# Trainium2 kernel: hybrid decoder layer, tokens turned raw, the norm's factor applied with the modulation, filler products

## The chip, the cores and the metric

The kernel runs on one core of one Trainium2 chip. Its metric is the device time of one execution in microseconds: a median over several runs. Besides these, one execution was recorded by the hardware profiler; all rows below are from it.

## The reference

One decoder layer, batch 1, 1024 tokens, width 1024, all float32. What matters here is its beginning:

```
shift, scale, gate = silu(c) @ w_ada + b_ada
h    = rms_norm(x, norm_gain) * (1 + scale) + shift
proj = h @ w_in        # q | kv | gates | z_attn | u | z_ssm | merge gates, 4376 columns
```

After it come sparse attention in three branches (compressed, selected, sliding window), a diagonal state-space model on the 256 columns `u`, gated projections of both, the output projection `w_out` with the residual, and a final RMS norm. rms_norm(x, gain) is x * rsqrt(mean(x * x) + 1e-6) * gain.

## The kernel before, in words

Each engine has its own program, written out by hand; semaphores tie them together. An instruction waits at the head of its engine's queue, and all behind it waits too.

To come near float32 exactness with TensorE's faster format, a value is kept as two parts, high (rounded) and low (the rest), and a product a·b is made of three: high·high, high·low, low·high. The hidden state h is kept turned (features on partitions, tokens along the row) in `ht_hi` and `ht_lo`, 8 row blocks k of 128 features by 1024 tokens.

The opening stage makes h:

- Loads. SyncE issues the 8 tiles of x (`xs`), block 0 of w_ada (`ada`, 4 transfers), the first weights (`wraw`, the u columns), then blocks 1 to 3 of w_ada, 4 transfers each, then masks and tables. ScalarE's queue issues the identity and the small rows (`prow`). GpSimd's queue issues, once the last tile of x has landed, the state model's B, D and C (`bb`, `dcol`, `cld`).
- Norm. ScalarE squares each tile of x and sums (`junk`, `ss`); VectorE and ScalarE make the factor `rs` for four tiles at a time; `scaled_tokens` on VectorE multiplies the tiles by it, and only then TensorE turns them (64 transposes), ScalarE and VectorE taking turns at copying the results to `xt`.
- Modulation. `modulation_sums(j)` on TensorE multiplies silu(c) with block j of w_ada (8 products, 32 columns of weights each); `modulation_rows(j)` on ScalarE copies the result to `mrow`; `modulation_columns(j)` turns it on TensorE; `modulation(j)` on VectorE makes from it shift (`modc`) and gain times (1 + scale) (`g1`) of features 2j and 2j + 1. Between the sums of block 0 and its columns stand the transposes of `cld`.
- Hidden state. For each k, `h_scaled` (VectorE, tensor_scalar) computes xt * g1 + shift, `h_high` (ScalarE) rounds it, `h_lo` (VectorE) subtracts the rounded from the full.
- First products. `state_input(k, cc)` on TensorE makes the u columns, 6 products of 512 columns for block k and token half cc, into the banks 0 to 3; between them stand the sums and columns of blocks 1 to 3. Sums of block 1 and two waits (high and low part of the first weights) stand ahead of the first.

Then `project` makes the other columns of `proj`, tile by tile, TensorE being the engine with the most to do from here to the end.

The change touches the engine programs for ScalarE (from line 860), VectorE (from line 1243) and TensorE (from line 1787). The queue order around the first products before:

```
modulation_sums(0)
... transposes of cld, into bank 3
modulation_columns(0)
modulation_sums(1)
... waits: high part, low part of the first weights
```

Line numbers of helpers: L1769 is every TensorE product, L1772 every transpose, L849 every ScalarE activation, L1240 every tensor_tensor of VectorE, L648 those of GpSimd.

Of the kernel before, what the change touches and what calls it, by code (L numbers as in the profile page):

```python
# [22 lines left out]
P = 128  # L23
SEQ = 1024
# [3 lines left out]
HALF = 512  # L28
# [198 lines left out]
def build(nc, x, c, w_ada, b_ada, norm_gain, w_in, pe_cmp_k, w_cmp_k1, b_cmp_k1, w_cmp_k2,  # L227
# [6 lines left out]
    def at(name, shape, dt, offset):  # L234
        return nc.alloc_sbuf_tensor_at(name, shape, dt, offset=offset)
# [35 lines left out]

    mrow = [at(f"mrow{s}", [P, 4, P], F, R_W + KT * CW * 4 * 2 + 2048 * s) for s in range(2)]
    junk = at("junk", [P, D_MODEL], F, R_W + KT * CW * 4 * 4)

    top = [R_C]

# [200 lines left out]
               KS_: False, KW_: False}  # L477

    NH = KT + 1
    SUM_BANK = (2, 1, 4, 5)  # L480
    COLUMN_BANK = (0, 6, 7, 6)

    def h_parts(k):
# [40 lines left out]
    with nc.Block() as block:  # L524
# [320 lines left out]
        def _(act):  # L845
# [14 lines left out]
            for i in range(ST):  # L860
                act.wait_ge(s_x[i], 16)
                if i >= 1:
                    act.wait_ge(s_sq, i)
                a(junk[:, :], xs[:, i, :], ACT.Square, accum_out=ss[:, i:i + 1]).then_inc(s_sq, 1)
                if i % 4 == 3:
                    act.wait_ge(s_var, i // 4 + 1)
                    a(rs[:, i - 3:i + 1], ss[:, i - 3:i + 1], ACT.Sqrt).then_inc(s_sd, 1)
            for cc in range(NC_HALF):
                for k in range(0, KT, 2):
                    n = KT * cc + k  # L870
                    act.wait_ge(s_xtr, n + 1)
                    a(xt[:, k, cc * HALF:(cc + 1) * HALF], bank[4 + n % 4]).then_inc(once("xta"), 1)
                if cc == 0:
                    act.wait_ge(once("pcol"), 1)
                    a(dt_[:, :], pcol[:, 32:40], ACT.Exp).then_inc(once("dt"), 1)
                    a(scol[:, :, :], pcol[:, 48:56].unsqueeze(2).to_broadcast([P, KT, 32]), ACT.Silu).then_inc(s_silu, 1)
            def split_w(w):
                n = CHUNKS[w][1]
                act.wait_ge(s_raw, 16 * (w + 1))
# [22 lines left out]
            act.wait_ge(s_raw, 16)  # L902
            a(whi[0][:, :, 0:256], wraw[:, :, 0:256]).then_inc(s_whi, 1)
            h_high(0)
            for r in range(2):
                act.wait_ge(once("ctr"), 1)
                a(ct[r][:, :, :], bank[3][:, P * r:P * r + P].rearrange("p (t c) -> p t c", t=SSM_T)).then_inc(once("ctev"), 1)
            modulation_rows(1)
            h_high(1)
            act.wait_ge(once("pw_arg"), 1)  # L910
# [7 lines left out]
            h_high(5)  # L918
            modulation_rows(3)
            h_high(6)  # L920
            h_high(7)
            split_w(1)

# [311 lines left out]
        def _(dve):  # L1235
# [3 lines left out]
            def tt(o, a, b, op):  # L1239
                return V.tensor_tensor(o, a, b, op)  # L1240


            dve.wait_ge(s_prow, 16 * 6)
            V.tensor_copy(prow[32:40, :].rearrange("t (g s) -> t g s", g=2),
                          dtr[32:40, :].unsqueeze(2).to_broadcast([SSM_T, 2, SS])).then_inc(once("dtx"), 1)
            dve.wait_ge(once("ptr"), 1)
            V.tensor_copy(pcol[:, :], bank[3][:, 0:PROWS]).then_inc(once("pcol"), 1)

            def scaled_tokens(b):

                four = slice(4 * b, 4 * b + 4)
                dve.wait_ge(s_sq, 4 * b + 4)
                V.tensor_scalar(ss[:, four], ss[:, four], 1.0 / D_MODEL, EPS, ALU.mult, ALU.add).then_inc(s_var, 1)
                dve.wait_ge(s_sd, b + 1)
                V.reciprocal(rs[:, four], rs[:, four]).then_inc(s_rs, 1)
                dve.wait_ge(s_rs, b + 1)
                for i in range(4 * b, 4 * b + 4):
                    V.tensor_scalar(xs[:, i, :], xs[:, i, :], rs[:, i:i + 1], None, ALU.mult).then_inc(s_xn, 1)

            def turned_tokens(b, k):  # L1260

                n = KT * b + k
                dve.wait_ge(s_xtr, n + 1)
                V.tensor_copy(xt[:, k, b * HALF:(b + 1) * HALF], bank[4 + n % 4]).then_inc(once("xtd"), 1)

            scaled_tokens(0)
            turned_tokens(0, 1)
            turned_tokens(0, 3)
            scaled_tokens(1)
            turned_tokens(0, 5)  # L1270
            turned_tokens(0, 7)
            for k in range(1, KT, 2):
                turned_tokens(1, k)
            dve.wait_ge(once("pcol"), 1)

            def first_weights_low(half):
# [25 lines left out]
            dve.wait_ge(once("xta"), 8)  # L1302
# [462 lines left out]
        def _(pe):  # L1765
# [19 lines left out]
            def modulation_sums(j):  # L1785

                pe.wait_ge(s_blk[j], 64)
                if j == 0:
                    pe.wait_ge(s_silu, 1)
                if j == 2:  # L1790
                    pe.wait_ge(once("xta"), 8)
                    pe.wait_ge(once("xtd"), 8)
                o = bank[SUM_BANK[j]]
                for a_ in range(2):
                    for q in range(4):
                        ins = mm(o[32 * q:32 * q + 32, :], scol[:, 4 * a_ + q, :],
                                 ada[:, a_, j, q, :, :].rearrange("p m f -> p (m f)"), a_ == 0, a_ == 1)
                ins.then_inc(s_mod, 1)

            def modulation_columns(j):  # L1800

                pe.wait_ge(once("mrow"), j + 1)
                if j >= 1:
                    pe.wait_ge(once("xtd"), 8)
# [6 lines left out]
            pe.wait_ge(s_prow, 16 * 6)  # L1811
            pe.wait_ge(once("dtx"), 1)
            tr(bank[3][:, 0:PROWS], prow[0:PROWS, :], PROWS).then_inc(once("ptr"), 1)
            for n in range(16):
                cc, k = divmod(n, KT)
                if k == 0:
                    pe.wait_ge(s_xn, 4 * cc + 4)
                if n >= 4:
                    if n % 2 == 0:
                        pe.wait_ge(once("xta"), (n - 4) // 2 + 1)  # L1820
                    else:
                        pe.wait_ge(once("xtd"), (n - 5) // 2 + 1)
                for q in range(4):
                    ins = tr(bank[4 + n % 4][:, P * q:P * q + P], xs[:, 4 * cc + q, P * k:P * k + P])
                ins.then_inc(s_xtr, 1)
            def bank_free(n):

                m = n - 4
# [15 lines left out]
            for r in range(2):  # L1844
# [3 lines left out]
            modulation_sums(1)  # L1848
            pe.wait_ge(s_whi, 1)
            pe.wait_ge(once("wlo0"), 1)  # L1850

            def state_input(k, cc):

                if k == 4:
                    pe.wait_ge(s_wlo, 1)
                if k == 0:
                    pe.wait_ge(s_hlo, cc + 1)
                else:
                    pe.wait_ge(s_hlo, k + 2)
                if k == 0 and cc == 1:  # L1860
                    pe.wait_ge(once("mrow"), 2)
                    pe.wait_ge(once("ctev"), 2)
                for ct_ in range(2):
                    i = 2 * ct_ + cc
                    cs, ts = slice(P * ct_, P * ct_ + P), slice(cc * HALF, (cc + 1) * HALF)
                    parts = ((whi[0], ht_hi), (whi[0], ht_lo), (wlo[0], ht_hi))
                    for m, (l, r) in enumerate(parts):
                        ins = mm(unit_bank(i), l[:, k, cs], r[:, k, ts], k == 0 and m == 0, k == KT - 1 and m == 2)
# [9 lines left out]
            ins.then_inc(s_unit, UU)  # L1878

            def project(w, tiles=range(ST)):  # L1880
                pe.wait_ge(s_whi, w + 1)
# [466 lines left out]
```

## Time and profile before

| | |
|---|---|
| median of 3 runs | 935.52 us (935.25 to 935.66) |
| the profiled execution | 934.83 us |
| its span (first to last instruction) | 932.9 us |
| TensorE products busy | 893.1 us (96%), 5577 instructions |
| VectorE / ScalarE / GpSimd busy | 525.2 / 416.9 / 210.5 us |
| DMA | 59.46 MB, mean 64 GB/s |

All rows give microseconds from the span's start. A row of instructions in order of time has: start, duration, engine, line, operation, output<-inputs, shapes, how many were merged; in brackets the idle time ahead of it and what ended it. PE is TensorE's products, PEld its weight loads, DVE VectorE, ACT ScalarE, POOL GpSimd, SPq SyncE's queue. TensorE overlaps products, so the pitch of a run (start to start) is what one costs, and the duration is longer. An f32 product (not fp32r) is two instructions. Banks 2 and 3 are named `slc_max` and banks 4 and 5 `win_max` in the rows.

### The profile page before, as it was taken

The page shows a single profiled execution, that of the slowest core. Times are in us where ns is not written, and L with a number is a line of the kernel's source. Part 1 is how long each engine was busy: PE and PEld are TensorE (multiplying, and loading weights), DVE is VectorE, ACT ScalarE, POOL GpSimd, SP SyncE. Part 2 cuts the span into 40 slices and gives each one's busy share as a digit, 9 for nine tenths or more (in the row PEclk, how much of TensorE's full clock was granted, in tenths as well). Part 3 has the DMA queues.
Part 4 walks back from the last instruction along what each step waited for, and adds up shares of the span by engine and source line. Part 5 has one row for each costly group of instructions (what it writes and reads, how often), then busy time and mean ns, then how long its engine had stood idle before and what let it go on. Part 6 is the DMA issues. An engine that isn't in the chain of part 4 may idle for free. (4 is left out here: it accounts for less than half of the span.)

```text
span 932.9 us, 14437 instructions
## 1 busy us (share of the span) xinstructions
PE 893.1 (96%) x5577; PEld 735.0 (79%) x5577; DVE 525.2 (56%) x1098; ACT 416.9 (45%) x828; POOL 210.5 (23%) x203
## 2 busy tenths in 40 slices
PE   2799999999999999999999999999999999999997
PEld 2478999789999777777777776888888888887885
DVE  3652374359665697797798796732223122237454
ACT  6732232522345478778778768621111111133221
POOL 3359812111000103212212212255652000000000
PEclk9999999999999999999999999999999999999998
DMA  9956052041010000000000001333232121133222
GB/s 300 332 154 97 5 117 69 1 95 46 1 47 1 1 1 1 2 1 1 1 1 1 2 1 35 86 96 96 63 107 69 38 55 36 59 123 136 90 91 91
DMA packets 61092, 59.46 MB, mean 64 GB/s; under 512 B 10240, under 2 KB 53824, under 8 KB 61008
## 3 DMA queue, kind: packets, MB, share of 16 engines
q1 hardware_dynamic: 58768, 53.90, 20.1%
q0 software_dynamic: 2000, 4.54, 1.8%
q8 instruction: 45, 0.74, 0.3%
q14 instruction: 23, 0.19, 0.1%
q10 hardware_dynamic: 256, 0.09, 0.0%
HBM read 52.69 MB, written 5.24 MB: 62 GB/s over the span
## 5 line engine op out<-in xcount | busy, mean ns | idle before, releaser
L1240 DVE TENSOR_TENSOR plo<-pt,phi 128x512 fp32r<-128x512 f32 x192 | 106.2, 567 | 37.0 <-ACT phi L849 36.6
L849 ACT ACTIVATE pt<-bank 128x512 f32<-128x512 f32 (+1 forms) x208 | 99.6, 479 | 51.4 <-PE bank L1769 50.8
L1769 PE MATMUL bank<-q,k 128*128 128x512 f32 (+3 forms) x384 | 102.4, 348 | 0.4 <-ACT phi L849 0.4
L849 ACT ACTIVATE phi<-bank 128x512 fp32r<-128x512 f32 (+1 forms) x208 | 99.6, 479 | 0.0
L1769 PEld LDWEIGHTS bank<-q,k 128*128 128x128 f32 x384 | 63.0, 189 | 13.4 <-ACT phi L849 4.1
L648 POOL TENSOR_TENSOR qa<-qa,otmp 128x256 f32<-128x256 f32 x32 | 27.2, 851 | 198.4 <-DVE otmp L1240 198.4
L1562 DVE TENSOR_REDUCE mx<-slc_max 128x1 f32<-128x128 f32 (+3 forms) x64 | 48.2, 753 | 11.1 <-PE slc_max L1769 9.3
L1769 PE MATMUL bank<-ht_hi,dhi 128*128 128x512 f32 x128 | 49.8, 389 | 0.0
L1769 PE MATMUL bank<-ht_lo,dhi 128*128 128x512 f32 x128 | 49.8, 389 | 0.0
L1769 PE MATMUL bank<-ht_hi,dlo 128*128 128x512 f32 x128 | 49.8, 389 | 0.0
L1240 DVE TENSOR_TENSOR dtm<-bank,dsig 128x512 f32<-128x512 f32 x16 | 11.1, 691 | 64.4 <-ACT dsig L849 64.4
L1769 PE MATMUL bank<-phi,vhi 128*65 128x512 f32 (+3 forms) x128 | 45.9, 359 | 1.2 <-ACT osb L849 0.9
L1769 PE MATMUL bank<-whi,ht_hi 128*128 128x256 f32 (+1 forms) x160 | 46.6, 291 | 0.0
L1769 PE MATMUL win_max<-whi,ht_hi 128*128 128x256 f32 (+1 forms) x160 | 46.3, 289 | 0.0
L849 ACT ACTIVATE dsig<-bank 128x512 f32<-128x512 f32 x16 | 9.5, 597 | 80.2 <-PE bank L1769 80.2
L1769 PE MATMUL bank<-wlo,ht_hi 128*128 128x256 f32 (+1 forms) x160 | 45.3, 283 | 0.0
L1769 PE MATMUL win_max<-wlo,ht_hi 128*128 128x256 f32 (+1 forms) x160 | 45.3, 283 | 0.0
L1769 PE MATMUL win_max<-whi,ht_lo 128*128 128x256 f32 (+1 forms) x160 | 45.2, 283 | 0.0
L1769 PE MATMUL bank<-whi,ht_lo 128*128 128x256 f32 (+1 forms) x160 | 45.2, 282 | 0.0
L1769 PE MATMUL bank<-plo,vhi 128*65 128x512 f32 (+3 forms) x128 | 42.3, 330 | 0.0
L1769 PE MATMUL bank<-phi,vlo 128*64 128x512 f32 (+3 forms) x128 | 42.2, 330 | 0.0
L1569 DVE TENSOR_REDUCE mx<-win_max 128x1 f32<-128x640 f32 (+2 forms) x64 | 41.5, 648 | 0.0
(445 smaller groups left out, 2600.6 us busy)
## 6 DMA issues: line engine op xcount, KB each, us to landing
ada<-in_w_ada SPq DMA_DIRECT2D x16, 512.0 KB, 10.1
draw<-in_w_in SPq DMA_DIRECT2D x16, 512.0 KB, 4.0
wraw<-in_w_in SPq DMA_DIRECT2D x7, 1024.0 KB, 5.7
xs<-in_x SPq DMA_DIRECT2D x8, 512.0 KB, 8.5
gstage<-in_w_ada POOLq DMA_DIRECT2D x16, 256.0 KB, 3.0
oraw<-in_w_out SPq DMA_DIRECT2D x8, 512.0 KB, 6.6
xr<-in_x SPq DMA_DIRECT2D x8, 512.0 KB, 4.2
out<-yr SPq DMA_DIRECT2D x7, 512.0 KB, 2.9
```

The costliest lines, as they stand in the source:

```text
L648: return nc.gpsimd.tensor_tensor(o, a, b, op)
L849: return nc.scalar.activation(o, i, fn, **kw)
L1240: return V.tensor_tensor(o, a, b, op)
L1562: V.tensor_reduce(m[:, i, 1:2], slc_max[:, 0:P * (i + 1)], AX.X, ALU.max).then_inc(once("msr"), 1)
L1569: V.tensor_reduce(m[:, i, 2:3], win_max[:, 0:P * min(i + 1, WIN_TILES + 1)], AX.X, ALU.max)\
L1769: return T.matmul(o, l, r, start=start, stop=stop, **kw)
```

## The change

Tokens are turned raw: TensorE transposes each tile of x as soon as it lands, two banks per tile, and VectorE alone copies them to `xt`. The factor `rs` is made once for all eight tiles, spread to a row on all partitions by a product of ones with a diagonal (`rdiag`) into banks 6 and 7, copied to `rsb` by ScalarE, and multiplied in by `h_scaled`, which is now (xt * g1) * rsb. The shift is added where the parts are made: as the bias of `h_high` and the scalar of `h_lo`.

TensorE runs products whose result isn't used: three after the transposes, one between the columns of block 0 and the sums of block 1 (`keep_running`). The transposes of `cld` move behind block k = 4, into bank 7, their copies on ScalarE behind the high part of k = 6. The sums of block 2 follow k = 1 as before, those of block 3 now stand inside k = 3, its columns behind k = 3. `state_input` waits for the high part first, and for the low parts only ahead of the products that read them; its products are ordered by parts. Banks of the sums change from (2, 1, 4, 5) to (2, 4, 5, 4).

```diff
-    SUM_BANK = (2, 1, 4, 5)
+    SUM_BANK = (2, 4, 5, 4)
@@ ScalarE
-                if i % 4 == 3:
-                    act.wait_ge(s_var, i // 4 + 1)
-                    a(rs[:, i - 3:i + 1], ss[:, i - 3:i + 1], ACT.Sqrt).then_inc(s_sd, 1)
-            for cc in range(NC_HALF):
-                for k in range(0, KT, 2):
...
-                    a(xt[:, k, cc * HALF:(cc + 1) * HALF], bank[4 + n % 4]).then_inc(once("xta"), 1)
...
+            act.wait_ge(s_var, 1)
+            a(rs[:, :], ss[:, :], ACT.Sqrt).then_inc(s_sd, 1)
+            act.wait_ge(once("pcol"), 1)
+            a(scol[:, :, :], pcol[:, 48:56].unsqueeze(2).to_broadcast([P, KT, 32]), ACT.Silu).then_inc(s_silu, 1)
+            for hf in range(2):
+                act.wait_ge(s_xtr, 2 * ST + hf + 1)
+                a(rsb[:, hf * HALF:(hf + 1) * HALF], bank[6 + hf]).then_inc(once("xta"), 1)
+            a(dt_[:, :], pcol[:, 32:40], ACT.Exp).then_inc(once("dt"), 1)
...
-                    a(ht_hi[:, k, cols], xt[:, k, cols]).then_inc(s_hhi, 1)
+                    a(ht_hi[:, k, cols], xt[:, k, cols], ACT.Identity, bias=modc[:, k:k + 1]).then_inc(s_hhi, 1)
@@ VectorE
-            scaled_tokens(0)
-            turned_tokens(0, 1)
...
+            def turned_tokens(i):
+                for hf in range(2):
+                    n = 2 * i + hf
+                    dve.wait_ge(s_xtr, n + 1)
+                    V.tensor_copy(xt[:, 4 * hf:4 * hf + 4, P * i:P * i + P], bank[4 + n % 4].rearrange("p (k t) -> p k t", k=4))\
+                        .then_inc(once("xtd"), 1)
...
+            dve.wait_ge(s_sq, ST)
+            V.tensor_scalar(ss[:, :], ss[:, :], 1.0 / D_MODEL, EPS, ALU.mult, ALU.add).then_inc(s_var, 1)
+            dve.wait_ge(s_sd, 1)
+            V.reciprocal(rs[:, :], rs[:, :]).then_inc(s_rs, 1)
...
+            tt(rdiag[:, :, :], ident[:, :].unsqueeze(1).to_broadcast([P, ST, P]),
+               rs[:, :].unsqueeze(2).to_broadcast([P, ST, P]), ALU.mult).then_inc(s_xn, 1)
...
-                    V.tensor_scalar(xt[:, k, cols], xt[:, k, cols], g1[:, k:k + 1], modc[:, k:k + 1], ALU.mult, ALU.add)\
-                        .then_inc(s_h32, 1)
+                    V.scalar_tensor_tensor(out=xt[:, k, cols], in0=xt[:, k, cols], scalar=g1[:, k:k + 1], in1=rsb[:, cols],
+                                           op0=ALU.mult, op1=ALU.mult).then_inc(s_h32, 1)
...
-                    tt(ht_lo[:, k, cols], xt[:, k, cols], f(ht_hi[:, k, cols]), ALU.subtract).then_inc(s_hlo, 1)
+                    V.scalar_tensor_tensor(out=ht_lo[:, k, cols], in0=xt[:, k, cols], scalar=modc[:, k:k + 1],
+                                           in1=f(ht_hi[:, k, cols]), op0=ALU.add, op1=ALU.subtract).then_inc(s_hlo, 1)
@@ TensorE
+            for i in range(ST):
+                pe.wait_ge(s_x[i], 16)
+                for hf in range(2):
+                    n = 2 * i + hf
+                    if n >= 4:
+                        pe.wait_ge(once("xtd"), n - 3)
+                    for q in range(4):
+                        ins = tr(bank[4 + n % 4][:, P * q:P * q + P], xs[:, i, P * (4 * hf + q):P * (4 * hf + q) + P])
+                    ins.then_inc(s_xtr, 1)
...
+            def keep_running(n):
+                for _ in range(n):
+                    mm(bank[1], onesq[:, :], xs[:, 0, 0:HALF], True, True)
+            pe.wait_ge(once("vc0"), 1)
+            keep_running(3)
+            pe.wait_ge(s_xn, 1)
+            pe.wait_ge(once("xtd"), 2 * ST)
+            for hf in range(2):
+                mm(bank[6 + hf], onesq[:, :], rdiag[:, 4 * hf:4 * hf + 4, :].rearrange("p i t -> p (i t)"), True, True)\
+                    .then_inc(s_xtr, 1)
...
             modulation_sums(0)
-            pe.wait_ge(once("pcol"), 1)
-            pe.wait_ge(once("cld"), 16 * 2 * SSM_T)
-            for r in range(2):
-                ins = tr(bank[3][:, P * r:P * r + P], cld[r][:, :])
-            ins.then_inc(once("ctr"), 1)
             modulation_columns(0)
+            keep_running(1)
             modulation_sums(1)
...
+                pe.wait_ge(s_hhi, part_no)
+                for m, (l, r) in enumerate(((whi[0], ht_hi), (wlo[0], ht_hi), (whi[0], ht_lo))):
+                    if m == 1 and k in (0, 4):
+                        pe.wait_ge(once("wlo0") if k == 0 else s_wlo, 1)
+                    elif m == 2:
+                        pe.wait_ge(s_hlo, part_no)
...
             for k in range(KT):
                 state_input(k, 0)
-                if k in (0, 2, 4):
-                    modulation_columns(k // 2 + 1)
+                if k == 3:
+                    modulation_sums(3)
+                elif k == 2:
+                    modulation_columns(2)
                 ins = state_input(k, 1)
-                if k in (1, 3):
-                    modulation_sums(k // 2 + 2)
+                if k in (0, 3):
+                    modulation_columns(1 if k == 0 else 3)
+                elif k == 1:
+                    modulation_sums(2)
+                elif k == 4:
+                    state_columns()
```

## Rows read from the trace of the kernel before

**Rows 1.** TensorE's products in order of time, from the C transposes to the next projection.
```profile
32.69 0.41 PE L1772 MATMUL slc_max<-ident,cld 128*128 128x128 f32 x2 [1.67 <-DMA cld<-in_c_im]
32.93 0.60 PE L1772 MATMUL bank<-ident,mrow 128*128 128x128 f32 x4
33.46 1.92 PE L1769 MATMUL bank<-ada,scol 128*32 128x512 f32 x16
37.16 0.47 PE L1769 MATMUL bank<-ht_hi,whi 128*128 128x512 f32 x1 [1.77 <-DVE ht_lo L1240]
...
40.21 0.40 PE L1769 MATMUL slc_max<-ht_hi,wlo 128*128 128x512 f32 x1
40.75 0.50 PE L1769 MATMUL bank<-ht_hi,whi 128*128 128x512 f32 x1
...
65.39 0.40 PE L1769 MATMUL win_max<-ht_hi,whi 128*128 128x512 f32 x1
```

**Rows 2.** SyncE's issues: last transfer of blocks 0, 1, 3; first weights second.
```profile
12.18 1.16 SPq L534 DMA_DIRECT2D ada<-in_w_ada  x1
13.38 2.10 SPq L540 DMA_DIRECT2D wraw<-in_w_in  x1
...
21.92 2.69 SPq L534 DMA_DIRECT2D ada<-in_w_ada  x1
...
36.26 1.31 SPq L534 DMA_DIRECT2D ada<-in_w_ada  x1
```

**Rows 3.** The same four in the DMA view: count, size, us from issue to landing.
```profile
ada<-in_w_ada SPq DMA_DIRECT2D x1, 512.0 KB, 9.9
wraw<-in_w_in SPq DMA_DIRECT2D x1, 1024.0 KB, 12.9
...
ada<-in_w_ada SPq DMA_DIRECT2D x1, 512.0 KB, 11.0
...
ada<-in_w_ada SPq DMA_DIRECT2D x1, 512.0 KB, 9.7
```

**Rows 4.** ScalarE in order of time: last square, weights' high part, first high parts.
```profile
16.51 1.06 ACT L849 ACTIVATE junk<-xs 128x1024 f32<-128x1024 f32 x1
...
31.58 1.90 ACT L849 ACTIVATE whi<-wraw 128x2048 fp32r<-128x2048 f32 x1
34.86 1.15 ACT L849 ACTIVATE ht_hi<-xt 128x512 fp32r<-128x512 f32 x2 [1.38 <-DVE xt L1299]
```

**Rows 5.** VectorE in order of time: low part of half the weights, first low parts.
```profile
35.20 1.22 DVE L1240 TENSOR_TENSOR wlo<-wraw,whi 128x1024 fp32r<-128x1024 f32 x1
36.33 1.29 DVE L1240 TENSOR_TENSOR ht_lo<-xt,ht_hi 128x512 fp32r<-128x512 f32 x2
```

**Rows 6.** The last product, then slices of 1 us: busy times, clock, DMA share, GB/s.
```profile
925.57 0.39 PE L1769 MATMUL win_max<-ohi,mlo 128*128 128x512 f32 x1
...
927.00:928.00 1.00, 0.00 (x0) 0.00 (x0) 0.49 (x1) 0.48 (x1) 0.00 (x0) 0.98 0.00 0
928.00:929.00 1.00, 0.00 (x0) 0.00 (x0) 0.42 (x3) 0.45 (x3) 0.00 (x0) 0.50 0.00 0
```

**Rows 7.** TensorE in order of time: transposes of the tokens, first three groups.
```profile
15.94 1.97 PE L1772 MATMUL win_max<-ident,xs 128*128 128x128 f32 x8 [5.10 <-DVE xs L1258]
17.70 1.92 PE L1772 MATMUL bank<-ident,xs 128*128 128x128 f32 x8
21.25 1.09 PE L1772 MATMUL win_max<-ident,xs 128*128 128x128 f32 x8 [1.63 <-ACT xt L849]
```

**Rows 8.** VectorE's groups by shape: count, then busy us, mean ns, idle before.
```profile
L1760 DVE SCALAR_TENSOR_TENSOR yr<-yr,oss,fgb 128x1024 f32<-128x1024 f32 x7 | 9.0, 1285 | 0.2
L1547 DVE SCALAR_TENSOR_TENSOR qc<-qa,qc 128x512 fp32r<-128x512 f32 x8 | 8.7, 1090 | 0.2 <-ACT qc L849 0.2
```

**Rows 9.** End of GpSimd's state chain, and TensorE's first product that needs it.
```profile
98.90 3.16 POOL L749 TENSOR_SCALAR cp<-cp 128x1152 f32<-128x1152 f32 x1
...
104.86 1.92 PE L1769 MATMUL bank<-cp,bbar 64*16 64x128 f32 x32
```

More of the change, by code:

```diff
@@ L273, in build @@
     junk = at("junk", [P, D_MODEL], F, R_W + KT * CW * 4 * 4)
+    rdiag = at("rdiag", [P, ST, P], F, R_W + KT * CW * 4 * 4)
+    rsb = at("rsb", [P, SEQ], F, R_W + KT * CW * 4 * 4 + 4096)
     top = [R_C]
@@ L864, in _ @@
                 a(junk[:, :], xs[:, i, :], ACT.Square, accum_out=ss[:, i:i + 1]).then_inc(s_sq, 1)
-                if i % 4 == 3:
-                    act.wait_ge(s_var, i // 4 + 1)
-                    a(rs[:, i - 3:i + 1], ss[:, i - 3:i + 1], ACT.Sqrt).then_inc(s_sd, 1)
-            for cc in range(NC_HALF):
-                for k in range(0, KT, 2):
-                    n = KT * cc + k
-                    act.wait_ge(s_xtr, n + 1)
-                    a(xt[:, k, cc * HALF:(cc + 1) * HALF], bank[4 + n % 4]).then_inc(once("xta"), 1)
[L873 to L876, printed above, removed]
+            act.wait_ge(s_var, 1)
[6 more added lines that the diff above has]
+            a(dt_[:, :], pcol[:, 32:40], ACT.Exp).then_inc(once("dt"), 1)
             def split_w(w):
@@ L904, in _ @@
             h_high(0)
-            for r in range(2):
-                act.wait_ge(once("ctr"), 1)
-                a(ct[r][:, :, :], bank[3][:, P * r:P * r + P].rearrange("p (t c) -> p t c", t=SSM_T)).then_inc(once("ctev"), 1)
             modulation_rows(1)
@@ L920, in _ @@
             h_high(6)
+            for r in range(2):
+                act.wait_ge(once("ctr"), 1)
+                a(ct[r][:, :, :], bank[7][:, P * r:P * r + P].rearrange("p (t c) -> p t c", t=SSM_T)).then_inc(once("ctev"), 1)
             h_high(7)
@@ L1240, in tt @@
                 return V.tensor_tensor(o, a, b, op)
[L1243 to L1264, printed above, removed]
-            scaled_tokens(0)
-            turned_tokens(0, 1)
[L1268 to L1273, printed above, removed]
+            def turned_tokens(i):
[4 more added lines that the diff above has]
+                        .then_inc(once("xtd"), 1)
@@ new lines, in _ @@
+            for i in range(ST):
+                turned_tokens(i)
+                if i == 2:
+                    dve.wait_ge(s_prow, 16 * 6)
+                    V.tensor_copy(prow[32:40, :].rearrange("t (g s) -> t g s", g=2),
+                                  dtr[32:40, :].unsqueeze(2).to_broadcast([SSM_T, 2, SS])).then_inc(once("dtx"), 1)
+                elif i == 3:
+                    dve.wait_ge(once("ptr"), 1)
+                    V.tensor_copy(pcol[:, :], bank[3][:, 0:PROWS]).then_inc(once("pcol"), 1)
@@ L1274, in _ @@
+            dve.wait_ge(s_sq, ST)
+            V.tensor_scalar(ss[:, :], ss[:, :], 1.0 / D_MODEL, EPS, ALU.mult, ALU.add).then_inc(s_var, 1)
+            dve.wait_ge(s_sd, 1)
+            V.reciprocal(rs[:, :], rs[:, :]).then_inc(s_rs, 1)
+            dve.wait_ge(s_rs, 1)
+            dve.wait_ge(s_id, 16)
+            tt(rdiag[:, :, :], ident[:, :].unsqueeze(1).to_broadcast([P, ST, P]),
+               rs[:, :].unsqueeze(2).to_broadcast([P, ST, P]), ALU.mult).then_inc(s_xn, 1)
             dve.wait_ge(once("pcol"), 1)
@@ L1298, in h_scaled @@
                 for cols in h_parts(k):
-                    V.tensor_scalar(xt[:, k, cols], xt[:, k, cols], g1[:, k:k + 1], modc[:, k:k + 1], ALU.mult, ALU.add)\
-                        .then_inc(s_h32, 1)
-            dve.wait_ge(once("xta"), 8)
+                    V.scalar_tensor_tensor(out=xt[:, k, cols], in0=xt[:, k, cols], scalar=g1[:, k:k + 1], in1=rsb[:, cols],
+                                           op0=ALU.mult, op1=ALU.mult).then_inc(s_h32, 1)
+            dve.wait_ge(once("xta"), 2)
+            dve.wait_ge(once("xtd"), 2 * ST)
             def h_lo(k):
@@ L1789, in modulation_sums @@
                     pe.wait_ge(s_silu, 1)
-                if j == 2:
-                    pe.wait_ge(once("xta"), 8)
-                    pe.wait_ge(once("xtd"), 8)
                 o = bank[SUM_BANK[j]]
@@ L1803, in modulation_columns @@
                 if j >= 1:
-                    pe.wait_ge(once("xtd"), 8)
+                    pe.wait_ge(once("xta"), 2)
                     pe.wait_ge(once("modc"), j)
@@ L1810, in _ @@
             pe.wait_ge(s_id, 16)
[L1811 to L1825, printed above, removed]
+            for i in range(ST):
+                pe.wait_ge(s_x[i], 16)
[6 more added lines that the diff above has]
+                    ins.then_inc(s_xtr, 1)
+                if i == 3:
+                    pe.wait_ge(s_prow, 16 * 6)
+                    pe.wait_ge(once("dtx"), 1)
+                    tr(bank[3][:, 0:PROWS], prow[0:PROWS, :], PROWS).then_inc(once("ptr"), 1)
+            def keep_running(n):
[8 more added lines that the diff above has]
+                    .then_inc(s_xtr, 1)
             def bank_free(n):
@@ L1841, in _, with state_columns @@
             modulation_sums(0)
-            pe.wait_ge(once("pcol"), 1)
-            pe.wait_ge(once("cld"), 16 * 2 * SSM_T)
-            for r in range(2):
-                ins = tr(bank[3][:, P * r:P * r + P], cld[r][:, :])
-            ins.then_inc(once("ctr"), 1)
             modulation_columns(0)
+            keep_running(1)
             modulation_sums(1)
+            def state_columns():
+                pe.wait_ge(once("cld"), 16 * 2 * SSM_T)
+                for r in range(2):
+                    ins = tr(bank[7][:, P * r:P * r + P], cld[r][:, :])
+                ins.then_inc(once("ctr"), 1)
             pe.wait_ge(s_whi, 1)
-            pe.wait_ge(once("wlo0"), 1)
             def state_input(k, cc):
[L1854 to L1868, printed above, removed]
+                part_no = cc + 1 if k == 0 else k + 2
+                ts = slice(cc * HALF, (cc + 1) * HALF)
+                pe.wait_ge(s_hhi, part_no)
[4 more added lines that the diff above has]
+                        pe.wait_ge(s_hlo, part_no)
+                    for ct_ in range(2):
+                        ins = mm(unit_bank(2 * ct_ + cc), l[:, k, P * ct_:P * ct_ + P], r[:, k, ts],
+                                 k == 0 and m == 0, k == KT - 1 and m == 2)
                 return ins
@@ L1872, in _ @@
                 state_input(k, 0)
-                if k in (0, 2, 4):
-                    modulation_columns(k // 2 + 1)
+                if k == 3:
+                    modulation_sums(3)
+                elif k == 2:
+                    modulation_columns(2)
                 ins = state_input(k, 1)
-                if k in (1, 3):
-                    modulation_sums(k // 2 + 2)
+                if k in (0, 3):
[4 more added lines that the diff above has]
+                    state_columns()
             ins.then_inc(s_unit, UU)
+            pe.wait_ge(once("ctev"), 2)
             def project(w, tiles=range(ST)):
```

## The prediction

> **What bounds the kernel now.** I read the clock and busy lines of the page first, then TensorE's instructions in order of time through the opening stage, then the DMA issues, then the other engines there. The span is 932.9 us and TensorE is busy for 893.1 us of it; nearly all of its idle time lies in the first 37 us. The first state product (hidden state split into a high and a low part, times the u columns) starts at 37.16; from there the products are packed, and the first product of the next projection starts at 65.39 [rows 1]. So whatever moves 65.39 moves the end by the same amount, if nothing later stops it; the question is what moves it.
>
> Just before 37.16 three things can be seen in [rows 1]. The two transposes of the state's C matrix waited 1.67 us for a transfer, until 32.69. The transposes of the modulation rows (32.93) stand behind them in the same queue, and from them goes a chain over VectorE and ScalarE (modulation, scaling, high part, low part) that ends in the wait of 1.77 us before 37.16. And the sums of block 1 start at 33.46. What that last row doesn't show is how little they could have been earlier: the last of the four transfers of block 1 was issued at 21.92 and landed 11.0 us later, at 32.92 [rows 2, 3]. The chain is the later of two roads that end close together; the other is the weights' road.
>
> **The change, part by part.** *Turning the raw tokens.* The transposes no longer wait for the norm: they take each tile as it lands. The norm's factor goes through a diagonal (one VectorE pass of 1024, priced at the 1.22 of a tensor_tensor [rows 5]), two f32 products of 512 columns, and two ScalarE copies of 0.6 each. The last square of the tokens runs at 16.51 and is done at 17.7 even in the old order [rows 4], so the last tile has landed by then; its eight transposes (1.1, [rows 7]) and two copies end by 18.3; a table load of 1.3 for the square root, root, reciprocal, diagonal (1.6) bring 20.6 at the latest, two products of 0.86 (two fillers' worth, 4 passes of 0.43, an estimate from 16 concurrent passes in 1.92) bring 22.4, the factor is in SBUF by 23. Here the gain is large: before, the transposes ran until 29. The three fillers (2.6) end by 19 and hide behind the diagonal.
>
> *Row sums of block 0.* Their last transfer lands at 12.18 + 9.9 = 22.1 [rows 2, 3], so they run from 22.4 to 24.3; row copy 0.6, transposes 0.5: 25.4, since the C transposes are gone from ahead of them. The single filler ends at 26.3. Modulation, three small VectorE instructions, 0.7 (an estimate), scaling 2 x 0.65 (now with a tensor operand): 27.5.
>
> *First weights.* They land at 13.38 + 12.9 = 26.3 [rows 2, 3]. Their high part takes 1.90 and stands ahead of the high part of the hidden state (1.15 for two halves) in ScalarE's queue [rows 4]: 28.2 and 29.4. VectorE's low part of half the weights (1.22) ends at 29.5, the low part of the hidden state (1.29 for two halves) at 30.8 [rows 5]. So the whole chain is ready at 30.8 where it ended at 37.1 before.
>
> *What is late next.* Block 1's sums stand ahead of the first products in TensorE's queue, as before, and the change moves no transfer: same queues, same order, so 32.92 stays. Ready data, but sums from 32.95 and 1.85 us of them (1.92 with the drain, [rows 1]): the first product could start at 34.8, 2.36 us earlier. Behind it: 28.23 us from first product to next projection (65.39 - 37.16). Out of that goes the gap before 40.75, whose distance to the product before is 0.54 where 0.23 is the pitch: -0.31 [rows 1]. Into it come the two C transposes, +0.24 (32.69 to 32.93). The copy of block 2's rows stands in ScalarE's queue behind two high parts and two sines, worked out to end some 0.3 us after TensorE asks for it: +0.3. Block 2 lands before 40 and is asked for 6 us after the first product; block 3 lands at 36.26 + 9.7 = 46.0 [rows 2, 3] and is asked for 13 us after it, both in time. Sum: 34.8 + 28.23 - 0.31 + 0.24 + 0.3 = 63.26, a gain of 2.13 us, if TensorE runs at its full clock throughout.
>
> *The clock.* I expect that it doesn't. After the one filler TensorE is idle from 26.3 to 32.95, 6.7 us. In the trace of before it never idles so long once it runs: its pauses of 1.67 and 1.77 us left the products at 37.16 at full pitch [rows 1]. At the kernel's end the last product starts at 925.57 and is over at 925.96, and the granted clock is 0.98 in the slice from 927 and 0.50 in the slice from 928 [rows 6], the 1.2 GHz level, some 2 us after the last work. So it will be at 1.2 GHz when block 1's sums start. How long it stays there: the token transposes started after a pause at 15.94 at half pitch (8 in 1.97, 8 in 1.92, the last over at 19.62) and were at full pitch at 21.25 (8 in 1.09) [rows 7], so the rise came 3.7 to 5.3 us after work began. (The page's clock figure isn't printed lower there; the pitch tells it.) Work at half rate loses half its time: 1.85 to 2.65, middle 2.25 us. The four rounds of block 1's sums (3.4 us and a little more at 1.2 GHz) take nearly all of it, the first products the rest. With it 63.26 becomes 65.1 to 65.9, middle 65.5: the gain is eaten. On clocks the Trainium skill ("TensorE: Matmul & The Clock Gate", Part 1) says that the throttled state is the default and activity releases it, and that the moment of release differs from run to run of one kernel; by that rule the loss would vary from run to run, which no row here can show since in the kernel before the wait for C hides it.
>
> *ScalarE's Identity with bias in place of Copy.* The trace has no Identity; bounds: the Copy's price (0) or a table load of 1.28 before each group of high parts. Either way it falls in waits: the chain has 30.8 against 34.8, and later high parts have idle time of 1 to 3 us before them. I take 0. The Trainium skill ("ScalarE: Activation LUTs", Table sets) says that identity is in every table set, so no load; no run here shows that.
>
> *VectorE's scaling and low part.* tensor_scalar becomes scalar_tensor_tensor, and so does the low part. Rows for this operation: 1.285 for 1024 elements, and 1.090 for 512 in another layout with an fp32r output [rows 8]. At 1.285 each pair of k takes VectorE some 5.5 us against 5.6 to 7.9 on TensorE: hidden. At 2.2 for the low parts, the last pair comes 0.9 us late at TensorE. I take 1.285 (same shape), 0, and keep 0.9 as an end. A gain below nothing isn't to be had, because VectorE doesn't set the products' time.
>
> *Later stages.* GpSimd's state chain ends at 98.90 + 3.16 = 102.06 and TensorE asks for it at 104.86, 2.8 us later [rows 9]. It starts on VectorE's reciprocal after the last low part, which comes earlier against the products than before, so a shift of up to 2.8 us passes. Later waits follow TensorE's own work.
>
> **Sum.** 65.5 against 65.39: +0.1 us. The profiled execution (934.83, span 932.9) becomes 934.9; it lies 0.69 below the median of the timed runs, so the median goes from 935.52 to 935.6. A measurement can tell 0.2% here, 1.9 us.
>
> **Rivals.** *A, the clock holds.* The rate stays at 2.4 GHz over the 6.7 us (or rises within the first microsecond). For it: it held over 1.7 us twice. Against: it fell 2 us after the last product. Time: 63.26, -2.13, so 933.4: faster.
>
> *B, sums don't lift the clock.* If 32-column sums don't count towards the rise, the sums run wholly at 1.2 GHz (+1.85) and the full-width products after them again for 3.7 to 5.3 us (+1.85 to 2.65): 63.26 + 3.7 to 4.5 = 67.0 to 67.8, or +1.6 to +2.4, median 937.1 to 937.9, 937.5 in the middle. It decides from a stay of 8 us at half rate on. For it: the rise was only seen with transposes. Against: the sums of 33.46 and the idle around them didn't lower it. This one is slower than before.
>
> *C, VectorE sets the pace.* The low parts cost 2.2 each: 65.5 + 0.9 = 66.4, +1.0, 936.5. Against it: the layout of the 1.090 row is another. Within 0.2%.
>
> *D, the old chain was the only bound:* block 1 would have to land by 29, 4 us before it does; then the first product starts at 30.8 and the next projection at 59.3, 929.4. The landing speaks against it.
>
> **Numbers.** Forecast 0.60, A 0.17, B 0.12, C 0.08, D 0.03. Faster: A and D, 0.20. Slower: most of B and the tail of C, 0.12. Same: 0.68. The range takes in A and B's middle: 933.2 to 937.4. The forecast's own range is 935.0 to 936.2 (the two ends of the rise, 65.1 to 65.9, and 0.2 either way).
>
> **What would show it.** Right: block 1's sums start at 33.0 (within 0.5) after an idle stretch of over 6 us and take 3.4 us or more in place of 1.9; the first products after them start at 36 to 37; the tokens are turned by 18.3 and the low part of the hidden state is done by 31; the next projection starts at 65.5. Wrong: sums that take 1.9 (A), products of 0.43 pitch for over 2 us after them (B), waits on VectorE's low parts (C), or block 1 landing before 31.

## The result, and the profile after

The changed kernel takes 936.54 us (median of 22 runs, 935.77 to 937.53), the kernel before 935.35 (22 runs): a ratio of 1.0013, 95% interval 1.0007 to 1.0018. It is 1.2 us slower, less than the 0.2% that I had set as the bound for "slower", and more than nothing. The profiled execution has a span of 935.0 us.

The opening stage of the changed kernel, TensorE in order of time (columns as in the rows of before):

```profile
5.86 1.97 PE L1766 MATMUL win_max<-ident,xs 128*128 128x128 f32 x8 [5.86 <-DMA ident<-in_t_ident]
...
16.60 2.74 PE L1763 MATMUL bank<-xs,onesq 128*128 128x512 f32 x6
20.48 1.98 PE L1763 MATMUL bank<-rdiag,onesq 128*128 128x512 f32 x4 [1.14 <-DVE rdiag L1238]
22.39 1.92 PE L1763 MATMUL slc_max<-ada,scol 128*32 128x512 f32 x16
25.16 0.66 PE L1766 MATMUL bank<-ident,mrow 128*128 128x128 f32 x4 [0.84 <-ACT mrow L851]
25.65 1.02 PE L1763 MATMUL bank<-xs,onesq 128*128 128x512 f32 x2
34.47 3.64 PE L1763 MATMUL win_max<-ada,scol 128*32 128x512 f32 x16 [7.79 <-DMA ada<-in_w_ada]
38.04 0.80 PE L1763 MATMUL bank<-ht_hi,whi 128*128 128x512 f32 x1
38.64 0.50 PE L1763 MATMUL slc_max<-ht_hi,whi 128*128 128x512 f32 x1
...
67.03 0.40 PE L1763 MATMUL win_max<-ht_hi,whi 128*128 128x512 f32 x1
```

The tokens are turned by 16.6, twelve us sooner than the 29 of before, and nothing comes of it: the row at 34.47 says why. TensorE stood for 7.79 us, waiting for the transfer of block 1. The sums that follow take 3.64 us where [rows 1] show 1.92, so the first product is at 38.04, later than the 37.16 of before, and the next projection at 67.03 instead of 65.39. What the sums wait for, SyncE's issue and then the DMA view (last number: us from issue to landing, so 34.4):

```profile
22.30 2.85 SPq L536 DMA_DIRECT2D ada<-in_w_ada  x1
```

```profile
ada<-in_w_ada SPq DMA_DIRECT2D x1, 512.0 KB, 12.1
```

Slices of the same trace: length, TensorE busy, granted clock, DMA share, GB/s.

```profile
31.00:32.00 1.00, 0.00 (x0) 1.00 1.10 334
32.00:33.00 1.00, 0.00 (x0) 0.52 1.11 349
...
37.00:38.00 1.00, 1.00 (x8) 0.50 1.11 350
38.00:39.00 1.00, 1.00 (x7) 0.56 1.10 346
39.00:40.00 1.00, 1.00 (x6) 1.00 1.11 350
```

The clock falls to the 1.2 GHz level at 32.0, 5.4 us after the filler, and is back at 38.9. And that the data was ready, VectorE's first two low parts:

```profile
30.16 1.41 DVE L1300 SCALAR_TENSOR_TENSOR ht_lo<-xt,modc,ht_hi 128x512 fp32r<-128x512 f32 x2
```

They are done at 31.6, in time for a first product 6.5 us earlier than it was.

### The profile page after: what moved, and what is told of

Same layout as the page of the kernel before. It is cut to its first block and busy times, and to the rows that moved or that the text cites. A ratio compares the mean times of both kernels' runs of the same rounds, so it can differ in the third digit from the quotient of the medians.

```text
span 935.0 us, 14456 instructions
## 1 busy us (share of the span) xinstructions
PE 901.4 (96%) x5589; PEld 738.4 (79%) x5589; DVE 528.4 (57%) x1097; ACT 413.1 (44%) x820; POOL 210.8 (23%) x203
## 5 line engine op out<-in xcount | busy, mean ns | idle before, releaser
L1556 DVE TENSOR_REDUCE mx<-slc_max 128x1 f32<-128x128 f32 (+3 forms) x64 | 48.2, 753 | 11.1 <-PE slc_max L1763 9.3
L1238 DVE TENSOR_TENSOR dtm<-bank,dsig 128x512 f32<-128x512 f32 x16 | 11.1, 691 | 64.1 <-ACT dsig L851 64.1
```

Source lines behind the costliest of these rows:

```text
L1556: V.tensor_reduce(m[:, i, 1:2], slc_max[:, 0:P * (i + 1)], AX.X, ALU.max).then_inc(once("msr"), 1)
```

## The experiments

Each of the first five is an edit of the changed kernel or of the version named before it, and every time is the median beside the kernel before on the same chip, with the ratio's 95% interval.

**Eight fillers in place of one.**

```diff
             modulation_columns(0)
-            keep_running(1)
+            keep_running(8)
             modulation_sums(1)
```

> Changed kernel with eight fillers in place of one between the columns and sums of blocks 0 and 1. Theory (clock): in the changed kernel's trace the sums of block 1 start at 34.47 after 7.79 us of waiting, at a granted clock of 0.50, take 3.64 us instead of 1.92, and the rate is back only at 38.9. Eight fillers of 0.87 us end at 32.6, so only some 2 us of idle are left; the clock stays at 1.00, the sums take 1.9, and the next projection starts 2.1 to 2.3 us earlier than in the changed kernel: about 934.3, 1 us faster than the kernel before. Rival (dearer VectorE and ScalarE instructions set the pace of the first products): no change, 936.5. Rival (the transfer of block 1 is delayed by what TensorE reads): it lands later than 34.4 and the time rises above 937.

Measured: 934.54 us against 935.16, ratio 0.9993 (0.9984 to 1.0002); the changed kernel's own ratio, 1.0013 (1.0007 to 1.0018), lies wholly above this interval. TensorE in order of time, and a slice:

```profile
25.53 7.03 PE L1763 MATMUL bank<-xs,onesq 128*128 128x512 f32 x16
34.37 1.92 PE L1763 MATMUL win_max<-ada,scol 128*32 128x512 f32 x16 [1.80 <-DMA ada<-in_w_ada]
36.22 0.50 PE L1763 MATMUL bank<-ht_hi,whi 128*128 128x512 f32 x1
...
64.85 0.40 PE L1763 MATMUL win_max<-ht_hi,whi 128*128 128x512 f32 x1
```

```profile
33.00:34.00 1.00, 0.00 (x0) 1.00 1.10 348
```

Block 1 is as late as in the changed kernel (34.37), its sums are back at 1.92, the next projection is 2.18 earlier. The clock explains this difference; the dearer instructions of VectorE and ScalarE are the same in both.

**No filler at all.**

```diff
-            keep_running(3)
...
             modulation_columns(0)
-            keep_running(1)
             modulation_sums(1)
```

> Changed kernel without any filler product (neither the three nor the one). Theory (clock): the idle stretch ahead of the sums of block 1 becomes 0.9 us longer and the clock is at 0.50 there as it is with them, so the time is the changed kernel's within 0.5 us: 936.5. The three early fillers hid behind the diagonal; without them the two products with the diagonal may run at the same or half rate (1 to 2 us more), which is covered, because the low part is ready at 31.5 and the sums wait until 34.4. Rival (the fillers earn or cost something): more than 1 us away from the changed kernel.

Measured: 936.39 us against 935.16, ratio 1.0014 (1.0005 to 1.0023).

```profile
22.97 2.88 PE L1763 MATMUL slc_max<-ada,scol 128*32 128x512 f32 x16
...
34.46 3.64 PE L1763 MATMUL win_max<-ada,scol 128*32 128x512 f32 x16 [7.23 <-DMA ada<-in_w_ada]
...
66.92 0.40 PE L1763 MATMUL win_max<-ht_hi,whi 128*128 128x512 f32 x1
```

As with the four fillers, to 0.1 us at 66.92. Without the first three the sums of block 0 run partly at half rate (2.88; the granted clock is 0.50 in the slices from 22.0 to 24.0), which is covered by the wait for block 1. So the change's fillers buy nothing: three stand where there is cover, and one is too few for a stretch of 8 us.

**Sums of block 1 behind the first products.**

```diff
@@ ScalarE
             h_high(0)
-            modulation_rows(1)
             h_high(1)
+            modulation_rows(1)
@@ TensorE
             keep_running(1)
-            modulation_sums(1)
...
-                elif k == 2:
-                    modulation_columns(2)
+                elif k in (1, 2):
+                    modulation_columns(k)
                 ins = state_input(k, 1)
-                if k in (0, 3):
-                    modulation_columns(1 if k == 0 else 3)
+                if k == 0:
+                    modulation_sums(1)
+                elif k == 3:
+                    modulation_columns(3)
```

> Changed kernel with the sums of block 1 moved behind the first products (k = 0, both token halves), the columns of block 1 inside k = 1, and on ScalarE the high part of k = 1 ahead of the copy of block 1's rows. One filler as in the change. Theory (block 1's transfer, at the head of TensorE's queue, is what holds the first products): the first product starts at 30.3 instead of 38.0; the clock has fallen or falls during the 4 us of idle ahead of it or not, loss 0 to 2.5 us; block 1 (34.4) is asked for at about 34; gain against the changed kernel 2 to 4 us: 932.5 to 934.5. Rival (dearer VectorE and ScalarE instructions): the second block's chain (columns, modulation, scaling 2.5, high 2.3, low) leaves gaps ahead of k = 2 that eat it: 935.5 to 936.5.

Measured: 933.25 us against 935.16, ratio 0.9978 (0.9969 to 0.9987).

```profile
29.29 0.47 PE L1763 MATMUL bank<-ht_hi,whi 128*128 128x512 f32 x1 [1.83 <-ACT ht_hi L851]
...
34.17 1.92 PE L1763 MATMUL win_max<-ada,scol 128*32 128x512 f32 x16
37.53 0.60 PE L1766 MATMUL bank<-ident,mrow 128*128 128x128 f32 x4
40.02 1.92 PE L1763 MATMUL win_max<-ada,scol 128*32 128x512 f32 x16 [0.49 <-DMA ada<-in_w_ada]
44.70 0.66 PE L1766 MATMUL bank<-ident,mrow 128*128 128x128 f32 x4 [1.16 <-ACT mrow L851]
...
63.29 0.40 PE L1763 MATMUL win_max<-ht_hi,whi 128*128 128x512 f32 x1
```

```profile
30.00:32.00 2.00, 2.00 (x6) 0.70 1.10 336
32.00:33.00 1.00, 1.00 (x4) 0.50 1.11 350
33.00:34.00 1.00, 1.00 (x3) 0.50 1.13 352
34.00:35.00 1.00, 1.00 (x9) 0.90 1.06 348
```

This is the proof of the bound: the same turned tokens, the same dearer instructions, the same transfers, and 3.3 us less, because the first products no longer queue behind a transfer that they don't need. In this trace block 1 also landed earlier, at 33.0 (issued at 21.91, 11.1 to landing); the next version has it at 34.3 and takes the same time, so the gain doesn't rest on that. The first products fell to half rate here too, after a pause of only 1.83 us. With block 1 there at 33.0, TensorE itself was the last to be ready for its sums, by 1.2 us.

**The same with five fillers.**

```diff
             modulation_columns(0)
-            keep_running(1)
+            keep_running(5)
```

> The kernel with the sums of block 1 behind the first products, and five fillers in place of one ahead of the first products (25.65 to 30.0). Theory: TensorE keeps its full clock from the fillers into the first products at 30.3; these end at 33.5, block 1's sums follow its landing at 34.4 and take 1.9 at full rate; next projection at about 63: 4 us under the changed kernel, 932.5, and faster than the kernel before by 2.8. If the clock doesn't matter, it equals the version with one filler.

Measured: 933.43 us against 935.16, ratio 0.9982 (0.9973 to 0.9990).

```profile
29.55 0.79 PE L1763 MATMUL bank<-ht_hi,whi 128*128 128x512 f32 x1
...
34.30 1.92 PE L1763 MATMUL win_max<-ada,scol 128*32 128x512 f32 x16 [1.42 <-DMA ada<-in_w_ada]
...
44.83 0.66 PE L1766 MATMUL bank<-ident,mrow 128*128 128x128 f32 x4 [1.00 <-ACT mrow L851]
...
63.40 0.40 PE L1763 MATMUL win_max<-ht_hi,whi 128*128 128x512 f32 x1
```

I had expected 932.5 and a gain from the full clock; there is none. At full rate the first products are done early and TensorE waits 1.42 us for block 1, which landed at 34.3; at half rate it is busy until 34.2, with block 1 there since 33.0. The sums start at 34.2 to 34.3 both times, for two different reasons, and that the two times agree is in part a coincidence of the landings. With a landing of 34.3 the half rate would have been covered. A half rate costs only where the work it stretches is the last to be ready.

**Block 2's rows ahead of the sines** (on top of the five fillers).

```diff
@@ ScalarE
+            modulation_rows(2)
             a(pw[:, 2, :, :], pw[:, 0, :, :], ACT.Sin, scale=SIN_2PI / 2).then_inc(once("pw_fn"), 1)
             a(pw[:, 3, :, :], pw[:, 0, :, :], ACT.Sin, scale=SIN_2PI).then_inc(once("pw_fn"), 1)
-            modulation_rows(2)
```

> The version with late block 1 sums and five fillers, with ScalarE's copy of block 2's rows ahead of the two sines of the state model. In that version TensorE waited 1.00 us for this copy at 44.83. Theory: that wait goes, the next projection starts 0.8 to 1.0 us earlier (62.5), time 932.5. Rival (GpSimd's chain, which waits for the sines, becomes late): its chain ended 2.8 us ahead of TensorE's need before and starts 1 us later against it: no loss expected, but if it binds, no gain, 933.4.

Measured: 931.83 us against 935.03, ratio 0.9964 (0.9952 to 0.9977).

```profile
43.64 0.60 PE L1766 MATMUL bank<-ident,mrow 128*128 128x128 f32 x4
...
62.16 0.40 PE L1763 MATMUL win_max<-ht_hi,whi 128*128 128x512 f32 x1
```

The wait for the copy is gone and 1.24 us with it, somewhat more than the 1.0 expected.

**One part alone, on the kernel before: C's transposes late.**

```diff
@@ TensorE, kernel before
             modulation_sums(0)
-            pe.wait_ge(once("pcol"), 1)
-            pe.wait_ge(once("cld"), 16 * 2 * SSM_T)
-            for r in range(2):
-                ins = tr(bank[3][:, P * r:P * r + P], cld[r][:, :])
-            ins.then_inc(once("ctr"), 1)
             modulation_columns(0)
...
+                elif k == 5:
+                    pe.wait_ge(once("cld"), 16 * 2 * SSM_T)
+                    for r in range(2):
+                        c_ins = tr(bank[7][:, P * r:P * r + P], cld[r][:, :])
+                    c_ins.then_inc(once("ctr"), 1)
```

Their copies on ScalarE move too, behind the high part of k = 6.

> The kernel before with one part of the change alone: the transposes of the state's C matrix (which waited 1.67 us for a transfer) moved from ahead of the columns of block 0 to behind k = 5, in bank 7, their copies behind the high part of k = 6. Tokens are still scaled first. Theory (the old chain and block 1's transfer end close together, and TensorE has no long idle stretch here): columns of block 0 at 31.7, low part done about 1.2 us earlier, first product at 36.0 at full clock, gain 1.0: 934.3. This would be faster than the whole change. Rival (block 1's landing, 33 to 34.4, plus its sums of 1.9, sets the first product at 35 to 36.4 already): gain 0.7 to 1.2 less the part by which it lands later. Rival (the transposes of C were not on the road): no gain, 935.3.

Measured: 934.50 us against 935.03, ratio 0.9998 (0.9989 to 1.0007): the time can't tell it from none. The trace shows the mechanism:

```profile
31.45 0.66 PE L1772 MATMUL bank<-ident,mrow 128*128 128x128 f32 x4 [0.72 <-ACT mrow L849]
33.01 1.92 PE L1769 MATMUL bank<-ada,scol 128*32 128x512 f32 x16 [0.90 <-DMA ada<-in_w_ada]
35.80 0.47 PE L1769 MATMUL bank<-ht_hi,whi 128*128 128x512 f32 x1 [0.88 <-DVE ht_lo L1240]
```

The first product comes 1.36 us earlier than in [rows 1], with every pause from the sums of block 0 on under 1 us and the clock at 1.00. In this profiled execution (934.1) it was worth 0.7. The medians leave it open: seven of the 11 runs lie at 934.1 to 934.6, the other four at 935.6 to 936.2.

**Second traces of both kernels.**

> The changed kernel once more, for a second trace: does block 1 land at 34.4 again (theory: the landing moves with the kernel's start-up and is 33 to 34.5), is the clock at 0.50 when its sums start (yes), and are its sums 3.6 us.

> The kernel before once more, for a second trace of it: landing of block 1 (32.9 in the first) and start of the first product (37.16). If block 1 lands at 33 to 34.4 here too, the later landing in the changed kernel is not made by the change; the first product stays at 37.2, because the chain covers a landing of up to 35.2.

The changed kernel, once more (935.52 us):

```profile
33.72 3.35 PE L1763 MATMUL win_max<-ada,scol 128*32 128x512 f32 x16 [7.43 <-DMA ada<-in_w_ada]
...
65.66 0.40 PE L1763 MATMUL win_max<-ht_hi,whi 128*128 128x512 f32 x1
```

```profile
36.00:37.00 1.00, 1.00 (x9) 0.68 1.10 346
```

The kernel before, once more (935.14 us); its block 1 was issued at 22.07 and landed 11.0 us later:

```profile
33.65 1.93 PE L1769 MATMUL bank<-ada,scol 128*32 128x512 f32 x16
37.35 0.47 PE L1769 MATMUL bank<-ht_hi,whi 128*128 128x512 f32 x1 [1.78 <-DVE ht_lo L1240]
```

One kernel, two executions, and 1.4 us between them at the next projection (67.03 and 65.66): the landing differs by 0.7 and the rest is the clock, which came back 4.4 us after the sums' start in one and 2.9 in the other. The kernel before has 65.39 and 65.58. Its first landing of 32.9 was no accident: 33.1 here, 33.0 in the version with C's transposes late. In the two traces of the changed kernel it is 34.4 and 33.7, and in its five variants with the C loads in place 33.0 to 34.5.

**C's loads later.** In both kernels, GpSimd issues 16 small transfers of C between 19 and 28 us, beside block 1.

```diff
@@ GpSimd
-            for r, src in enumerate((C_RE, C_IM)):
-                for t in range(SSM_T):
-                    pool.dma_start(cld[r][SC * t:SC * t + SC, :]...
...
             tt(mag, z_re.unsqueeze(2).to_broadcast(J), jr, ALU.mult).then_inc(once("pw_arg"), 1)
+            for r, src in enumerate((C_RE, C_IM)):
+                for t in range(SSM_T):
+                    pool.dma_start(cld[r][SC * t:SC * t + SC, :]...
```

On the fastest version:

> The fastest version so far (late block 1 sums, five fillers, block 2's rows ahead of the sines) with GpSimd's 16 small loads of C issued after its first piece of the state chain instead of between 19 and 28 us. Theory under test: these small transfers, which run beside block 1 of w_ada, delay its landing (34.2 in that version). If so it lands at 32.5 to 33, the wait of 1.48 us ahead of its sums shrinks to nothing, and the time is 930.7 to 931.3. Rival (block 1's landing is set by the bytes ahead of it alone): it lands at 34 again and the time stays at 931.8. A loss would show as a wait for C (asked for at 53) or a late state chain on GpSimd.

On the changed kernel:

> The changed kernel with the same move of the C loads. If the small transfers delay block 1 (it landed at 34.4 and 33.7 in two traces of the changed kernel, 32.9 and 33.1 in two of the kernel before), it lands at 32.5 to 33, its sums still start at a clock of 0.50 and take 3.6, and the time falls from 936.5 to 935.0. If not, 936.5.

Measured: 931.41 us against 934.91, ratio 0.9966 (0.9953 to 0.9978), and 935.66 against 934.91, ratio 1.0008 (0.9999 to 1.0017). First the row of the fastest version, then that of the changed kernel with the move:

```profile
33.53 1.92 PE L1763 MATMUL win_max<-ada,scol 128*32 128x512 f32 x16 [0.54 <-DMA ada<-in_w_ada]
```

```profile
33.30 3.55 PE L1763 MATMUL win_max<-ada,scol 128*32 128x512 f32 x16 [7.05 <-DMA ada<-in_w_ada]
```

Both move the landing forward, by 0.7 and by 0.4 to 1.1 us, to 33.5 and 33.3, not to the 32.5 to 33 that I expected, and the intervals of the times overlap with those without the move. Two landings alone would prove little, since the versions with the loads in place range from 33.0 to 34.5. The bytes of SyncE's queue are firmer. Packets, MB and share up to 33.0, first in the changed kernel, then with the move:

```profile
q1 hardware_dynamic: 6693, 9.72, 90.2%
q1 hardware_dynamic: 6967, 9.99, 93.5%
```

In every trace with the loads in place it is 9.71 to 9.77 MB, without them 9.99 and 10.04; at the 348 GB/s of these slices, 0.27 MB are 0.8 us (an estimate). So the small transfers delay block 1 somewhat. They don't explain that it lands 1 us later in the changed order, since the kernel before has them too.

**What goes with the late landing.** By 33.0 all queues together have moved as much in the changed kernel as before (10.18 and 10.20 MB), so the total isn't lower. What differs is one more transfer, in the queue that the profile calls "instruction". It is a single packet of 0.02 MB. Packets, MB and share of 16 engines, from 27 to 28 in the changed kernel and from 33 to 34 in the version with late sums and one filler:

```profile
q8 instruction: 1, 0.02, 7.3%
q8 instruction: 1, 0.02, 6.8%
```

7.3% of 16 engines for 1 us is 1.2 us of one engine, about as much as block 1 is late. Of the ten traces with the C loads in place, six have this packet between 26 and 28 us, ahead of block 1's landing, and there block 1 lands at 33.7 to 34.5 (the changed kernel twice, eight fillers, no filler, late sums with five fillers, block 2's rows first). The other four have it behind the landing, after 33.0, and block 1 lands at 32.9 to 33.1 (the kernel before twice, C's transposes late, late sums with one filler). The kernel before has a smaller one as well, 0.01 MB between 32 and 33, and no late landing with it. Between late sums with one filler and with five, the only edit is four more fillers, and the packet moves from between 33 and 34 to between 26 and 27 us, the landing from 33.0 to 34.3. That the packet holds up one engine's share of block 1 would fit the size, but no run moves it alone, so it isn't shown as the cause.

## Why the prediction was right, and where it was off

*The bound.* Right: the chain of before was one of two roads with nearly the same end. Moving the tokens, the factor and C's wait made the chain end at 31.6 (forecast 30.8; the first weights' high part started at 27.07, where I had their landing at 26.3) and the first product went no earlier, because block 1's sums stood ahead of it. Shown by the wait of 7.79 us and by the version with late sums, which gains 3.3 us on the changed kernel with one reordering, and 3.1 with five fillers and block 1 as late as in the change (34.3).

*The clock.* Right in kind: TensorE fell to 1.2 GHz in the idle stretch and the sums took 3.64 in place of 1.92 (forecast 3.4 "and a little more"). Shown by the version with eight fillers, 2.0 us less in the median. Off in size: I had the rise 3.7 to 5.3 us after work began, from [rows 7] alone; the traces give 4.4, inside that, and 2.9, outside. The loss is half of it, 2.2 and 1.5 where I had 2.25.

*The sum after the sums' start.* I had 1.85 + 28.46 from the start of block 1's sums at full clock. With eight fillers it is 64.85 - 34.37 = 30.48, forecast 30.31. The profiled changed kernel, 34.47 + 30.31 + 2.2, gives 66.98; measured 67.03. The price of the new VectorE operation was 1.28 for 1024 (the end of my bounds that I had taken) and Identity came without a table load: ScalarE's first high parts followed the weights' without one. Nothing late came of either. The wait for the copy of block 2's rows, taken as 0.3, was 0.33.

*The term that was mis-sized: the landing.* "[T]he change moves no transfer: same queues, same order, so 32.92 stays." The order did stay, the landing didn't: 34.4 and 33.7, on the mean 1.1 us later. With it and the smaller loss by the clock (1.8 on the mean) my sum gives 63.26 + 1.1 + 1.8 = 66.2; the two traces have 67.03 and 65.66, 66.35 on the mean, 0.9 over the 65.49 of the two traces of before, and the medians differ by 1.2. The smaller loss by the clock hid part of the later landing; that the miss stayed this small owes something to luck. One of my ranges was too sure as well: the forecast's own, 935.0 to 936.2, took the landing as fixed, and the time of 936.54 is outside it, though inside the wide one. The cause of the later landing isn't shown. The C loads beside it are in both kernels. In ten traces it goes with the instruction packet, which comes between 26 and 28 us in both traces of the changed kernel, and behind the landing, between 36 and 37, in both of the kernel before. If that is it, "the change moves no transfer" held for the transfers that the program issues and failed for one that it doesn't.

*The rivals.* The clock holding (A) was refuted: 0.50 at the sums. Sums that don't lift the clock (B) as well: the rate rose within 0.9 us of the first full-width product in one trace and during the sums' tail in the other. VectorE as the pace (C): no wait for a low part in TensorE's list. Block 1 early (D): no. The slower result has none of these four as its cause; it came in the main from a term that I had held fixed.

*Later stages.* The shift of 1.6 us at the next projection is 2.0 at the last product of this profile (927.59 against 925.57, [rows 6]); the gain of the version with block 2's rows first, 3.2 us at 62.16, arrives as 3.2 in the median. Nothing later stopped a shift in either direction.

## What to carry to other kernels

Before shortening a chain, look up when the other inputs at the head of the same queue land; if they land just before the chain's end, the gain is the small distance between them, and the freed time turns into idle time that can cost the clock. Put work that waits for a late transfer behind the work that doesn't need it; here this reordering was worth 3.3 us. Fillers paid only where they covered most of the idle stretch and the work behind it was the last to be ready: in the changed order eight were worth 2.0 us and the change's own four nothing, and behind the reordering five gained nothing. The fastest version (sums of block 1 late, five fillers, block 2's rows ahead of the sines, C's loads late) takes 931.41 us, 0.34% under the kernel before; without the last step it is 931.83, which these runs can't tell apart.

## What the runs showed of the hardware that I had not expected

- The clock's fall is not tied to a fixed pause: it came 2.0 us after the last product at the end of the kernel before ([rows 6]), 5.4 us after the last filler in one trace of the changed kernel and 3.5 in the other; and in the version with late sums it fell at about 31, in running products, after a pause of 1.83 us, while the kernel before took pauses of 1.67 and 1.77 us at full rate.
- The rise came 4.4 and 2.9 us after the start of the same work in two executions of one program. By half of the difference, that was worth 0.7 us at the next projection. In the times alone it doesn't stand out: the changed kernel's 22 runs span 1.76 us, the kernel before's 1.56.
- A transfer issued in the same place of the same queue landed 12.1 us after its issue in one kernel and 11.0 in another (22.30 and 21.92), and 11.1 in the version with late sums and one filler. The long times go with a packet of 0.02 MB in the instruction queue, 7% of 16 engines for 1 us, ahead of the landing; that it is their cause was not tested.
